# Attention outputs with the values stationary on halves of the array, scores two units ahead, and matmuls that fill two waits, in a transformer kernel on one core

## The chip, the cores and the metric

The kernel runs on one core of a Trainium2 chip. The core has TensorE (PE, a 128 x 128 array that keeps one operand, the stationary, and streams the other, the moving, past it; results go to PSUM), VectorE (DVE), ScalarE (ACT), GpSimd (POOL) and SyncE (SP), which here only issues DMAs. The engines run their own instruction streams and wait for each other by semaphores. The metric is the device time of one execution in microseconds.

## The reference

The program is a chain of transformer layers over 512 tokens of 1024 numbers in fp32. The first layer has two attentions whose outputs are gated and added, then a mixture of 32 experts; two more layers follow and are not touched by the change. The two attentions, cut to what matters:

```
def chunk_causal_attention(q, k, v, scale):          # 8 heads, value width 64 ("MLA")
    s = einsum('bqhd,bkhd->bhqk', qi, k) * scale      # per block of 128 queries
    s = where(mask, s, NEG)
    p = softmax(s)
    return einsum('bhqk,bkhd->bqhd', p, v)            # then @ w_o_a

def indexed_sparse_attention(q, k, v, q_idx, k_idx, w_idx, top_k):   # "DSA", 8 heads of 64
    score = einsum('bqh,bqhk->bqk', wi, relu(logits)) # index scores
    _, sel = top_k(score, 128)                        # keys that a query may see
    s = einsum(...) * 64 ** -0.5                      # only over the selected keys
    return softmax(s) @ v                             # then @ w_o_b
y = sigmoid(g_a) * y_a + sigmoid(g_b) * y_b
```

## The kernel before

**Matmuls in three passes.** All weights are streamed as pieces of up to 512 KB into a ring of six buffers (`wraw`). ACT rounds a piece to its high part (`whi`, L1100), DVE subtracts to get the low part (`wlo`, L1753), and PE multiplies hi x hi, hi x lo and lo x hi (`project_tile`, L2678). A projection tile is the share of one piece for 128 tokens, six matmuls of 512 columns. The activations are held transposed and split as `AT_hi` and `AT_lo`. A chunk accumulates over its pieces in up to four PSUM banks, ACC[0] to ACC[3]; ACT empties them (L1123, L1212) and the next chunk's first tile waits for that (`acc_free`).

**Entry.** The first chunk, cqkv0, has four pieces of two slices of x each. The first matmul of all waits for the whole first piece and the first two slices to be split. ACT scales the emptied result by the root of the mean square of x, which it sums itself (L1145) from a second copy of x that comes by DMA.

**Attention.** `attention_beside` (PE L2757, ACT L1187, DVE L1866) runs 32 units, one head and one block of 128 queries each, with one projection tile of other work beside each unit. A unit has keys up to its own block, so 1 to 4 blocks of 128 keys. Its steps: PE multiplies queries and keys into PSUM (`scores`, L2764); DVE adds the mask and takes the maximum (`maxima`, L1874, negated by L1876); ACT takes the exponential and its sum (`exponentials`, L1201); PE transposes the probabilities (`probs_t`, L2705); DVE copies them to `pt` (L1887) and takes the reciprocal of the sum (L1889); PE multiplies with `pt` stationary and the values moving, 128 x 64 per key block (`output`, L2777); ACT takes the result out of PSUM, scaled by the reciprocal, into a token-major buffer (`out_of_psum`, L1194). The order on PE is written by hand: scores of unit i+1, the projection tile, transposes of unit i, output of unit i−1. In the DSA stage the heads are 64 wide, and the scores of two units use the two halves of the array's rows. In the MLA stage every fourth unit has no tile beside it. After each stage the token-major output is transposed once more ("oa", four groups between the projection tiles that follow; "ob", sixteen transposes at L2950) and split by ACT (L1130) and DVE (L1774) into `AT_hi` and `AT_lo` for the output projection (oa0 and oa1, ob0 and ob1). In the DSA stage DVE also runs rounds of the top-k search for the last query block (L2019, L2020) in the units 2 to 22. The tiles beside the DSA units are those of the gate gb; its sigmoid and DVE's multiplication with y (L2087) follow the stage.

**Gather.** Ahead of the experts, PE waits for the rows that POOL's indirect DMA gathers (`columns`, L3041), then transposes them and starts the first expert's gate and up projections (`gate_up`, L3059).

## Time and profile before

| | before |
|---|---|
| time, median of 3 runs (lowest to highest) | 1885.33 us (1884.79 to 1886.27) |
| profiled execution, own time | 1886.99 us |
| its span on the core | 1885.3 us |
| PE busy | 1855.7 us, 98% |
| DVE busy | 1166.9 us, 62% |
| ACT busy | 1035.0 us, 55% |
| POOL busy | 375.8 us, 20% |
| chain that ended last | PE 77%, DVE 13%, DMA 6% |
| DMA | 263.59 MB, mean 140 GB/s |

The span is the time between the first and the last instruction that the profiler saw. A busy PE is one that has a matmul in flight; successive matmuls overlap, so the cost of one in a row is read from the start of one to the start of the next, not from its own duration. The same matmul of 512 columns follows its predecessor at 0.23 us with the clock at full speed (2.4 GHz) and at 0.43 at half (1.2 GHz). A bracket at the end of a row of a timeline is the time that the engine was idle before, and what released it.

### The profile page before, as it was taken

The numbers are of one execution on the slowest core, as the hardware profiler recorded it, in microseconds if no ns is written. First come the engines' busy times: TensorE is split into PE (matmuls) and PEld (weight loads), VectorE is DVE, ScalarE is ACT, GpSimd is POOL, SyncE is SP. The second block draws the span as 40 slices with busy tenths as digits, with TensorE's granted clock in tenths as the row PEclk, the third lists the DMA queues.
The fourth block names the chain that finished last, engine by engine and source line by source line (L and its number), as shares of the span: only waits on it lengthen the run. The fifth ranks groups of instructions, "written<-read, shape, count | busy, mean of one in ns | idle before, by whom it ended". The sixth has DMA issues, their size and how long they took to land.

```text
span 1885.3 us, 26866 instructions
## 1 busy us (share of the span) xinstructions
PE 1855.7 (98%) x9982; PEld 1610.8 (85%) x9982; DVE 1166.9 (62%) x2459; ACT 1035.0 (55%) x1805; POOL 375.8 (20%) x455
## 2 busy tenths in 40 slices
PE   8999999999999999999999999999999999999998
PEld 8987767788777877789999999999888888888887
DVE  3345387764899999875444554455343645868872
ACT  5654443445687888764545554555443555445441
POOL 2601232010001101132122322133020101412310
PEclk9999999999999999999999999999999999999999
DMA  5411222128699999832233223223335521222131
GB/s 207 152 46 45 68 79 68 45 93 310 236 361 365 374 364 361 318 112 68 84 89 92 81 85 87 88 86 106 100 110 171 178 68 57 78 68 79 57 112 45
DMA packets 84852, 263.59 MB, mean 140 GB/s; under 512 B 9617, under 2 KB 18593, under 8 KB 84465
## 3 DMA queue, kind: packets, MB, share of 16 engines
q1 hardware_dynamic: 75456, 227.64, 35.9%
q0 software_dynamic: 8976, 33.69, 4.7%
q8 instruction: 81, 1.33, 0.3%
q10 hardware_dynamic: 288, 0.53, 0.1%
q14 instruction: 51, 0.41, 0.1%
HBM read 243.44 MB, written 14.16 MB: 137 GB/s over the span
## 4 chain that ended last, share of the span: by engine, by line
PE 77%; DVE 13%; DMA 6%; ACT 2%; issue 1%; POOL 0%; SPq 0%; DVEq 0%; ACTq 0%; POOLq 0%
PE pb L2678 60%; DVE wlo L1753 7%; DMA wraw<-weights 6%; PE pb L2705 5%; PE pb L3303 2%; PE pb L2764 2%; PE pb L2777 2%; PE pb L3193 1%; ACT whi L1100 1%; PE pb L3265 1%; PE pb L2741 1%; PE pb L3206 1%; PE pb L2727 1%; DVE AT_lo L2129 1%; PE pb L3204 1%
## 5 line engine op out<-in xcount | busy, mean ns | idle before, releaser
L2678 PE MATMUL pb<-whi,AT_hi 128*128 128x512 f32 (+4 forms) x1864 | 711.3, 382 | 10.5 <-DVE wlo L1753 8.5
L2678 PE MATMUL pb<-whi,AT_lo 128*128 128x512 f32 (+4 forms) x1864 | 676.2, 363 | 0.0
L1753 DVE TENSOR_TENSOR wlo<-wraw,whi 128x1024 fp32r<-128x1024 f32 (+4 forms) x430 | 494.8, 1165 | 292.5 <-ACT whi L1100 290.4
L2678 PE MATMUL pb<-wlo,AT_hi 128*128 128x512 f32 (+4 forms) x1864 | 674.8, 362 | 0.0
L1100 ACT ACTIVATE whi<-wraw 128x1024 fp32r<-128x1024 f32 (+4 forms) x446 | 440.3, 995 | 342.3 <-PE pb L2678 293.4
L2678 PEld LDWEIGHTS pb<-whi,AT_hi 128*128 128x128 f32 x1864 | 351.9, 189 | 59.7 <-issue 25.7
L2678 PEld LDWEIGHTS pb<-whi,AT_lo 128*128 128x128 f32 x1864 | 351.2, 188 | 39.6
L2678 PEld LDWEIGHTS pb<-wlo,AT_hi 128*128 128x128 f32 x1864 | 352.4, 189 | 33.5 <-issue 2.7
L2705 PE MATMUL pb<-arena 128*128 128x128 f32 (+1 forms) x892 | 132.4, 273 | 2.8 <-DVE AT_lo L1774 0.8
L2705 PEld LDWEIGHTS pb<-arena 128*128 128x128 f32 (+1 forms) x892 | 108.7, 140 | 28.9 <-issue 8.3
L3059 PE MATMUL pb<-whi,AT_hi 128*128 128x512 f32 x256 | 105.5, 412 | 2.6 <-DVE wlo L1753 2.3
L1080 POOL TENSOR_TENSOR arena<-arena 128x256 f32<-128x256 f32 x72 | 68.8, 959 | 178.3 <-ACT arena L1688 160.8
L3059 PE MATMUL pb<-whi,AT_lo 128*128 128x512 f32 x256 | 101.2, 395 | 0.0
L3059 PE MATMUL pb<-wlo,AT_hi 128*128 128x512 f32 x256 | 101.0, 395 | 0.0
L1136 ACT ACTIVATE arena<-pb 128x512 f32<-128x512 f32 (+2 forms) x94 | 58.2, 669 | 43.6 <-PE pb L2705 43.6
L1688 ACT ACTIVATE arena<-arena 128x512 f32<-128x512 f32 x64 | 39.8, 630 | 62.5 <-DVE arena L2542 46.8
L1201 ACT ACTIVATE arena<-arena,small 128x128 f32<-128x128 f32 (+3 forms) x64 | 36.0, 562 | 69.4 <-DVE small L1876 69.3
L1044 POOL TENSOR_TENSOR arena<-arena,small 128x512 f32<-128x512 f32 x8 | 13.4, 1675 | 280.7 <-DVE small L2439 280.7
L2358 DVE CUSTOM_DVE_ANT_0 arena<-pb,arena 128x256 f32<-128x256 f32 (+1 forms) x32 | 12.5, 392 | 86.9 <-PE pb L3193 86.9
L3059 PEld LDWEIGHTS pb<-whi,AT_hi 128*128 128x128 f32 x256 | 48.8, 191 | 17.6 <-DVE wlo L1753 8.3
L2347 DVE COPY arena<-pb 128x512 f32<-128x512 f32 (+1 forms) x32 | 21.0, 656 | 63.7 <-PE pb L2705 63.7
L954 POOL TENSOR_TENSOR wlo<-wraw,whi 128x1024 fp32r<-128x1024 f32 x16 | 38.8, 2423 | 107.2 <-ACT whi L1100 107.2
(364 smaller groups left out, 2627.2 us busy)
## 6 DMA issues: line engine op xcount, KB each, us to landing
wraw<-weights SPq DMA_DIRECT2D x328, 512.0 KB, 5.2
wraw<-weights SPq DMA_DIRECT2D x96, 384.0 KB, 3.1
x_mid<-arena POOLq DMA_DIRECT2D x8, 512.0 KB, 3.5
arena<-weights SPq DMA_DIRECT2D x6, 512.0 KB, 7.1
wraw<-weights SPq DMA_DIRECT2D x8, 336.0 KB, 8.2
arena<-arena SPq DMA_DIRECT2D x32, 65.0 KB, 3.3
arena<-x_t SPq DMA_DIRECT2D x4, 512.0 KB, 6.8
arena<-x SPq DMA_DIRECT2D x4, 512.0 KB, 8.9
```

What stands on the lines that cost most here:

```text
L954: pool.tensor_tensor(w_slot(wlo, p, p % SPL), raw_slot(p), w_slot(whi, p, p % SPL).bitcast(F32), ALU.subtract).then_inc(lo_done[p % SPL], 1)
L1080: pool.tensor_tensor(e2, q2, e2, ALU.mult).then_inc(S("gl_q"), 1)
L1100: act.activation(w_slot(whi, p, p % SPL), raw_slot(p), ACT.Copy).then_inc(hi_done, 1)
L1136: act.activation(dst, src, ACT.Copy, scale=scale).then_inc(tp_free[u % 2], 1)
L1688: act.activation(kq[n % 5], kq[n % 5], ACT.Exp).then_inc(S("gl_x"), 1)
L1753: dve.tensor_tensor(w_slot(wlo, p, p % SPL), raw_slot(p), w_slot(whi, p, p % SPL).bitcast(F32), ALU.subtract).then_inc(lo_done[p % SPL], 1)
L2678: mm = pe.matmul(ACC[bank][:, 0:n], a, b, start=kc == 0 and q == 0, stop=i == c["count"] - 1 and kk == per - 1 and q == 2)
L2705: tr = pe.transpose(TP[u % 2][0:b.shape[1], at:at + P], b, ident)
L2764: pe.matmul(SC[U % 2][:, 0:u["kw"]], u["q"], u["k"], start=True, stop=True).then_inc(att_s, 1)
L2777: mm = pe.matmul(TP[tu % 2][:, 0:u["dv"]], pt[:, P * b:P * b + P], u["v"][b], start=b == 0, stop=b == nb - 1)
L3059: mm = pe.matmul(ACC[n % 2].rearrange("p (w f) -> p w f", w=2), a, b, start=k == 0 and m == 0, stop=k == 7 and m == 2)
L3303: mm = pe.matmul(SC[m % 2][:, c0:c0 + rhs.shape[1]], lhs, rhs, start=True, stop=True)
```

## The change

- **Units in pairs.** Two heads of the same query block follow each other. One output step serves both: for each key block, the values of head 0 are stationary on columns 0 to 63 of the array and those of head 1 on 64 to 127, and the transposed probabilities are moving, 128 columns. The result is the transposed output, which ACT (`pair_hi`) and DVE (`pair_lo`) split straight into `AT_hi` and `AT_lo`. The token-major buffers, the transposes "oa" and "ob" and their splits go away.
- **Normalised before.** Since a query is now a column of the result, ACT scales the probabilities in place by the reciprocal (`normalised`) before PE transposes them.
- **Two units ahead.** Scores, maxima and exponentials of unit i+2 are issued in step i, with four score buffers in the DSA stage too. The DSA pairs of scores come at even i.
- **Tiles.** In the MLA stage the units 9, 17 and 25 have no tile; the stage holds four more tiles of qkvb2 and the loop behind it four steps fewer. In the DSA stage the top-k rounds go with the units 1 to 21, and the first two tiles of ob0 go before the last output.
- **Entry.** The first weight piece comes in two halves, the first on ACT's DMA queue, the second on SP's; the first two slices of x come apart; ACT, DVE and PE work by halves. Four matmuls of zeros of 512 columns go ahead of the first real one.
- **Gather.** Two matmuls of constants go ahead of `columns(0, 0)`.

```diff
@@ scores, outputs and order on PE (attention_beside) @@
                 def probs_t(i):
                     u, U = unit(i), U0 + i
-                    pe.wait_ge(att_p, U + 1)
+                    pe.wait_ge(S("att_n"), U + 1)
...
                 def output(i):
-                    u, U, tu = unit(i), U0 + i, TPU[name] + i
-                    pe.wait_ge(att_c, U + 1)
-                    pt, nb = u["pt"][i % len(u["pt"])], u["kw"] // P
+                    U, tu = U0 + i, TPU[name] + i
+                    nb = unit(i)["kw"] // P
+                    pe.wait_ge(att_c, pt_copies(U))
                     for b in range(nb):
-                        mm = pe.matmul(TP[tu % 2][:, 0:u["dv"]], pt[:, P * b:P * b + P], u["v"][b], start=b == 0, stop=b == nb - 1)
-                    mm.then_inc(att_o, 1)
+                        for side in range(2):
+                            u = unit(i - 1 + side)
+                            mm = pe.matmul(TP[tu % 2][64 * side:64 * side + 64, 0:P], u["v"][b], u["pt"][side][:, P * b:P * b + P],
+                                           start=b == 0, stop=b == nb - 1)
+                            if b == nb - 1:
+                                mm.then_inc(att_o, 1)
...
                 scores(0)
-                if in_pairs:
-                    scores(1)
+                scores(1)
                 for i in range(n + 1):
-                    if not in_pairs and i + 1 < n:
-                        scores(i + 1)
-                    if in_pairs and i % 2 and i + 1 < n:
-                        scores(i + 1)
-                        scores(i + 2)
+                    for ahead in ((i + 2, i + 3) if in_pairs and i % 2 == 0 else () if in_pairs else (i + 2,)):
+                        if ahead < n:
+                            scores(ahead)
+                    for tile in (tiles[i:i + 1] if i < n else tiles[n:]):
+                        if tile:
+                            project_tile(*tile)
+                    if i and i % 2 == 0:
+                        output(i - 1)
                     if i < n:
-                        if tiles[i]:
-                            project_tile(*tiles[i])
                         probs_t(i)
-                    elif len(tiles) > n:
-                        project_tile(*tiles[n])
-                    if i:
-                        output(i - 1)
@@ ACT @@
+                def pair_hi(i):
+                    U, tu = U0 + i, TPU[name] + i
                     act.wait_ge(att_o, U + 1)
+                    act.activation(pair_rows(AT_hi, unit(i)), TP[tu % 2][:, 0:P], ACT.Copy).then_inc(act_hi, 1)
+
+                def normalised(i):
+                    u, U = unit(i), U0 + i
                     act.wait_ge(att_r, U + 1)
-                    act.activation(u["o"], TP[tu % 2][:, 0:u["dv"]], ACT.Copy, scale=att_rl[:, U % 4:U % 4 + 1]
-                                   ).then_inc(tp_free[tu % 2], 1)
+                    s = u["sb"][U % len(u["sb"])][:, 0:u["kw"]]
+                    act.activation(s, s, ACT.Copy, scale=att_rl[:, U % 4:U % 4 + 1]).then_inc(S("att_n"), 1)
...
                 for i in range(n + 1):
                     if i + 1 < n:
-                        exponentials(i + 1)
+                        normalised(i + 1)
+                    if i + 2 < n:
+                        exponentials(i + 2)
...
-                    if i:
-                        out_of_psum(i - 1)
+                    if i and i % 2 == 0:
+                        pair_hi(i - 1)
@@ DVE @@
+                def pair_lo(i):
+                    u, tu = unit(i), TPU[name] + i
+                    los[0] += 1
+                    dve.wait_ge(act_hi, los[0])
+                    dve.tensor_tensor(pair_rows(AT_lo, u), TP[tu % 2][:, 0:P], pair_rows(AT_hi, u).bitcast(F32), ALU.subtract
+                                      ).then_inc(tp_free[tu % 2], 1)
...
                     if i + 1 < n:
-                        maxima(i + 1)
+                        inverse(i + 1)
+                    if i + 2 < n:
+                        maxima(i + 2)
...
+                    if i and i % 2 == 0:
+                        pair_lo(i - 1)
@@ entry on PE @@
-            for i in range(4):
-                pe.wait_ge(S("at_lo"), 2 * i + 2)
+            pe.wait_ge(S("pool_step"), 2)
+            for _ in range(4):
+                pe.matmul(ACC[3], v_a[:, 0, 0:P], v_a[:, 0, :], start=True, stop=True)
+            for kk in range(2):
...
+            for i in range(1, 4):
+                pe.wait_ge(S("at_lo"), 2 * i + 3)
                 project_piece("cqkv0", i)
@@ end of the DSA stage on PE @@
-            attention_beside("dsa", dsa_unit, 32, BESIDE_DSA, in_pairs=True)
...
-                for k in range(4):
-                    tr = pe.transpose(OB_AT[t][:, P * k:P * k + P], o_tokb[:, t, P * k:P * k + P], ident)
-                tr.then_inc(tp_ready, 1)
...
+            attention_beside("dsa", dsa_unit, 32, BESIDE_DSA + [("ob0", 0, 0), ("ob0", 0, 1)], in_pairs=True)
+            for n in range(2, 2 * NT):
+                if n < NT:
+                    ready("dsa", (8 * n + 7,))
+                project_tile("ob0", n // NT, n % NT)
@@ gather on PE @@
+            for _ in range(2):
+                pe.matmul(ACC[3], ones, cmask, start=True, stop=True)
             columns(0, 0)
```

How the order on PE moves is shown at two places. The first is the MLA stage, one pair of units with two and three key blocks. Before (L2705 transposes of probabilities, L2777 outputs, L2764 scores, L2678 a projection tile):

```order
L2678 MATMUL pb<-whi,AT_lo 128x512
L2705 MATMUL pb<-arena 128x128 x3
L2777 MATMUL pb<-arena 128x64 x2
L2764 MATMUL pb<-arena 128x128
L2678 MATMUL pb<-whi,AT_hi 128x512
```

After (L2828 outputs, L2754 transposes, L2813 scores, L2727 a projection tile):

```order
L2727 MATMUL pb<-whi,AT_lo 128x512
L2828 MATMUL pb<-arena 64x128 x4
L2754 MATMUL pb<-arena 128x128 x3
L2813 MATMUL pb<-arena 128x512
L2727 MATMUL pb<-whi,AT_hi 128x512
```

The output stood behind the transposes in every unit and has two matmuls of 64 columns here; now it stands ahead of them in every second unit, with four matmuls of 64 rows and 128 columns, and the scores behind are those of two units later.

The second is DVE in the middle of the DSA stage, one unit of three key blocks with its round of the top-k search, with the semaphores that an instruction waits for. Before (L1887 the copy of the transposed probabilities, L1889 the reciprocal, L2019 and L2020 the round, L1874 and L1876 the maximum of the next unit):

```order
L1887 COPY arena<-pb 128x384 [waits tp_ready,att_o]
L1889 RECIPROCAL small<-small 128x1 [waits att_p]
L2019 MAX small<-arena 128x8
L2020 MATCH_REPLACE arena<-small,arena 128x512 [waits dve_step]
L1874 ISA arena,small<-pb,arena 128x384 [waits att_s,dve_step]
```

After (L1931 the copy, L1915 the subtraction of `pair_lo`, L2071 and L2072 the round, L1909 the reciprocal, L1902 the maximum):

```order
L1931 COPY arena<-pb 128x384 [waits tp_ready,att_o]
L1915 TENSOR_TENSOR AT_lo<-pb,AT_hi 128x128 [waits act_hi]
L2071 MAX small<-arena 128x8
L2072 MATCH_REPLACE arena<-small,arena 128x512 [waits dve_step]
L1909 RECIPROCAL small<-small 128x1 [waits att_p,dve_step]
L1902 ISA arena,small<-pb,arena 128x384 [waits att_s]
```

In every second unit the subtraction, with its wait for ACT, stands ahead of the round, and the reciprocal of the next unit stands behind it, ahead of the maximum.

## Rows read from the trace of the kernel before

**Rows 1.** The page, busy time of each engine over the span:

```profile
PE 1855.7 (98%) x9982; PEld 1610.8 (85%) x9982; DVE 1166.9 (62%) x2459; ACT 1035.0 (55%) x1805; POOL 375.8 (20%) x455
```

**Rows 2.** The waits of PE: waiting line, releaser, us in total, times, longest:

```profile
PE pb L2678 <- DVE wlo L1753: 8.5, 2, 8.3
...
PE pb L3041 <- DMA arena<-x_all,arena: 2.1, 1, 2.1
```

**Rows 3.** Timeline of PE at entry: start, us, engine, line, operation:

```profile
13.48 0.48 PE L2678 MATMUL pb<-whi,AT_hi 128*128 128x336 f32 x1
13.76 0.40 PE L2678 MATMUL pb<-wlo,AT_hi 128*128 128x336 f32 x1
...
25.44 0.31 PE L2678 MATMUL pb<-whi,AT_lo 128*128 128x336 f32 x1
25.59 0.32 PE L2678 MATMUL pb<-whi,AT_hi 128*128 128x336 f32 x1
```

**Rows 4.** Timeline of ACT at entry:

```profile
16.09 1.06 ACT L1145 ACTIVATE arena<-arena 128x1024 f32<-128x1024 f32 x1 [1.79 <-DMA arena<-x]
...
24.83 1.82 ACT L1123 ACTIVATE arena<-pb,small 128x336 f32<-128x336 f32 x4
```

**Rows 5.** Timeline of PE in the MLA attention, five units in:

```profile
119.66 0.60 PE L2705 MATMUL pb<-arena 128*128 128x128 f32 x4
120.10 0.78 PE L2777 MATMUL pb<-arena 128*128 128x64 f32 x6
120.71 0.65 PE L2764 MATMUL pb<-arena 128*128 128x256 f32 x2
...
121.51 1.00 PE L2777 MATMUL pb<-arena 128*128 128x64 f32 x8
122.35 0.86 PE L2764 MATMUL pb<-arena 128*128 128x384 f32 x2
```

**Rows 6.** Timeline of DVE at the start of the MLA and DSA attention:

```profile
110.82 0.29 DVE L1874 CUSTOM_DVE_ANT_0 arena<-pb,arena 128x128 f32<-128x128 f32 x1 [3.27 <-PE pb L2764]
...
298.93 0.15 DVE L1876 TENSOR_SCALAR small<-small 128x1 f32<-128x1 f32 x1
```

**Rows 7.** Timeline of PE in the DSA attention, scores of two heads:

```profile
297.30 0.49 PE L2764 MATMUL pb<-arena 64*128 64x128 f32 x4
297.72 0.50 PE L2678 MATMUL pb<-whi,AT_hi 128*128 128x512 f32 x1
...
371.48 1.13 PE L2764 MATMUL pb<-arena 64*128 64x512 f32 x4
372.54 0.50 PE L2678 MATMUL pb<-whi,AT_hi 128*128 128x512 f32 x1
```

**Rows 8.** Stretches: us, busy time of PE, PEld, DVE, ACT, POOL, granted clock, DMA:

```profile
330.00:345.00 15.00, 14.60 (x80) 10.80 (x79) 13.73 (x43) 8.35 (x22) 4.71 (x2) 1.00 0.12 36
358.92:362.25 3.33, 3.33 (x15) 2.83 (x13) 2.10 (x8) 0.81 (x2) 0.00 (x0) 0.52 0.00 0
489.32:495.00 5.68, 5.68 (x13) 4.43 (x14) 5.58 (x12) 1.43 (x3) 0.00 (x0) 0.50 0.70 230
```

**Rows 9.** Timeline of PE in the DSA attention, the wait for a maximum:

```profile
357.19 1.12 PE L2764 MATMUL pb<-arena 64*128 64x512 f32 x2 [0.96 <-DVE small L1876]
```

**Rows 10.** Timeline of PE at the end of the DSA attention:

```profile
388.54 1.92 PE L2950 MATMUL pb<-arena 128*128 128x128 f32 x16
390.62 0.50 PE L2678 MATMUL pb<-whi,AT_hi 128*128 128x512 f32 x1 [0.16 <-DVE AT_lo L1774]
...
401.62 0.39 PE L2678 MATMUL pb<-whi,AT_hi 128*128 128x512 f32 x1
```

**Rows 11.** Timeline of DVE at the end of the DSA attention:

```profile
399.98 2.53 DVE L2087 TENSOR_TENSOR arena<-pb,arena 128x512 f32<-128x512 f32 x4
```

**Rows 12.** Timeline of DVE behind the gather:

```profile
495.97 1.23 DVE L1753 TENSOR_TENSOR wlo<-wraw,whi 128x1024 fp32r<-128x1024 f32 x1 [0.56 <-ACT whi L1100]
...
500.33 2.36 DVE L1753 TENSOR_TENSOR wlo<-wraw,whi 128x1024 fp32r<-128x1024 f32 x2 [0.46 <-ACT whi L1100]
```

More of the change, by code:

```diff
@@ L380, in copies, with pt_copies @@
             return U if U < AU["dil"] else U - 32
+        def pt_copies(U):
+            return (U + 1) // 2 if U < AU["mat0"] else copies(U) + 1 - 32
         raw_in = [S(f"raw_in{i}") for i in range(RAW)]
@@ L435, in build @@
         assert y_pos + 4096 + 3072 <= n_arena
[L436 removed]
+        s_sb2 = [work2[:, 512 * i:512 * i + 512] for i in (0, 1, 3)] + [view(a0 + 22528, 512)]
         pt2 = [work2[:, 2048:2560], work2[:, 2560:3072]]
@@ L754, in build @@
         left = tiles_of("qkvb0", "qkvb1")[8:]
-        left += [("qkvb2", 0, 0), ("qkvb2", 0, 1)]
-        BESIDE_MLA = [left[i - i // NT] if i % NT or i == 0 else None for i in range(8 * NT)] + left[-1:]
+        left += tiles_of("qkvb2")[:6]
+        BARE = (9, 17, 25)
+        BESIDE_MLA = [None if i in BARE else left[i - sum(b < i for b in BARE)] for i in range(33)]
+        assert len([tile for tile in BESIDE_MLA if tile]) == len(left)
         def mem_pair(l, i):
@@ L853, in _ @@
             for p in RING:
-                if p < 4:
+                if p == 0:
+                    for k in range(2):
+                        sp.dma_start(xT[:, k, :], A["x_t"][0][:, k, :]).then_inc(S("x_first") if k else S("x_in0"), 16)
+                elif p < 4:
                     sp.dma_start(xT[:, 2 * p:2 * p + 2, :], A["x_t"][p]).then_inc(S(f"x_in{p}"), 16)
@@ L908, in _ @@
             link(pool.memset(sqrt_ready, 1.0))
+            link(pool.memset(v_a[:, 0, :], 0.0))
             link(pool.memset(qaT[96:P], 0.0))
@@ L1393, in _ @@
                 after(CH[f"oa{i}"])
+            wait_used(act, "oa1")
             attention_beside("dsa", dsa_unit, 32, BESIDE_DSA,
                              (("gb0", gb[0], (14, 15, 16, 17)), ("gb1", gb[1], (30, 31, 32))), last_feed=False)
-            wait_used(act, "oa1")
-            for t in range(NT):
-                hi("ob", t, AT_hi[:, 8:12, P * t:P * t + P], ob_rows(t))
             wait_acc(act, CH["gb1"], 3)
@@ L2006, in _ @@
                              lambda i: None if i else feed(chunks[CH["qkvb0"]]["first"] + 1 + SPL))
-            for k in range(4):
-                lo("oa", k, AT_lo[:, 8 + k, :], tb("oa", k), AT_hi[:, 8 + k, :])
-            flow("qkvb2")
+            during(CH["qkvb2"], 1)
+            after(CH["qkvb2"])
             ROUNDS = TOPK // 8
@@ L2064, in _ @@
             top_rounds(done, early - done)
-            BESIDE_ROUNDS = sorted(set(range(2, 23)) - set(range(3, 13, 2)))[:ROUNDS]
+            BESIDE_ROUNDS = sorted(set(range(1, 22)) - set(range(3, 13, 2)))[:ROUNDS]
             assert len(BESIDE_ROUNDS) == ROUNDS
@@ L2864, in cq_t @@
                 transposes("cq", k, [cqkv[:, t, P * k:P * k + P] for t in range(NT)])
-            for i in range(4):
-                pe.wait_ge(S("at_lo"), 2 * i + 2)
+            pe.wait_ge(S("pool_step"), 2)
+            for _ in range(4):
+                pe.matmul(ACC[3], v_a[:, 0, 0:P], v_a[:, 0, :], start=True, stop=True)
+            for kk in range(2):
+                if kk == 0:
+                    pe.wait_ge(S("at_lo"), 2)
+                else:
+                    pe.wait_ge(S("at_lo"), 3)
+                    pe.wait_ge(lo_done[0], 1)
+                for t in range(NT):
+                    cols = slice(t * P, t * P + P)
+                    for q, (a, b) in enumerate(PASSES(AT_hi[:, kk, cols], AT_lo[:, kk, cols], first_half(whi, kk), first_half(wlo, kk))):
+                        mm = pe.matmul(ACC[t][:, 0:FIRST], a, b, start=kk == 0 and q == 0, stop=False)
+            mm.then_inc(piece_used, 1)
+            for i in range(1, 4):
+                pe.wait_ge(S("at_lo"), 2 * i + 3)
                 project_piece("cqkv0", i)
@@ L2902, in _ @@
             attention_beside("mla", mla_unit, 32, BESIDE_MLA)
[L2903 to L2913 removed]
+            for s in range(13):
+                if s < 10:
+                    project_tile("qkvb2", (s + 6) // NT, (s + 6) % NT)
+                else:
+                    project_tile(*GA[s - 10])
+                if s < 5:
+                    if s == 0:
                         pe.wait_ge(S("b_rot"), 1)
[L2915 to L2918 removed]
+                    if s < 4:
+                        half = (idx0, idx1)[s // 2]
+                        transposes("qi", s, [half[:, t, P * (s % 2):P * (s % 2) + P] for t in range(NT)])
                     else:
```

111 lines of the change are left out of this document (53 added, 58 removed).

## The prediction

> **What bounds the kernel now.** The page comes first: TensorE (PE) is busy 1855.7 us of a span of 1885.3, VectorE (DVE) 62%, ScalarE (ACT) 55% [rows 1]. So time goes only where PE does less, waits less or runs faster. The list of PE's waits is second: the largest are the start, 8.3 us in one piece, and the gather in front of the experts, 2.1 [rows 2]. The reader is to see how little waiting there is: nearly the whole sum has to come from instructions, and from stretches in which the clock is halved. Third are the timelines of the stretches that the change touches: entry [rows 3, 4], the MLA attention at 110 to 191 us [rows 5, 6], the sparse (DSA) attention at 297 to 390 [rows 6 to 9], its end [rows 10, 11] and the gather [rows 8, 12].
>
> The sum is made against the profiled execution, 1886.99 us (span 1885.3 and 1.7 around it). It lies 1.66 above the median of the runs, 1885.33, so I add the differences to the median. What a measurement of this kernel can tell from no change is about 0.2%, 3.8 us.
>
> **Entry.** The first matmuls follow each other at 0.28 us, as still at 13.48 and 13.76, and later at 0.15, as at 25.44 and 25.59; the first chunk's 96 end there [rows 3]. The record of the clock says nothing there, the spacing does. The fillers need only a memset, so that real work, which halves of the first piece let begin about 1 us sooner, meets the faster pace: the 20 between 8.3 and 13.76, times 0.13, are 2.6, so the first chunk ends 2.6 to 3.6 earlier, near 22.5. But the second chunk's first tile takes the accumulator that ACT empties in the group at 24.83 (four in 1.82, so the first near 25.3), and ACT's chain to it hangs on x, which arrives at 16.09 [rows 4]; the change adds no bandwidth. So the end of the wait stays near 25.35: a gain of 0.25, not of 3. The idle time of some 3 us that replaces the work is new, and the 2.1 us before the gather were followed by a halved clock [rows 2, 8]. Were that so here, 14 matmuls at 0.13 more would cost 1.8. Bounds: −0.25 without the fall, +1.6 with it; an execution in which x comes sooner could gain up to 3. I take **+1.5**, as the row of the gather is the nearest.
>
> **MLA attention.** (a) Outputs. Before, a unit of three blocks takes 0.61 to the next instruction and one of four 0.84 [rows 5], so 0.23 a block, and by that line 0.15 and 0.38 for one and two: 1.98 for the four sizes, 3.96 for the four pairs of a head pair. After, one pair is 2 x blocks instructions on two halves of the columns. No such half shows in this trace; the nearest rows are the scores of the DSA stage, two at once on halves of the array's rows: 0.42 for 128 columns and 1.06 for 512 [rows 7], so 0.213 per 128 columns for the two together and 0.21 beside them for leaving and entering the full array. Ahead of such a pair about 0.1 to 0.2 more may be lost, so I take 0.40 (0.21 to 0.45) for each visit. Ten blocks and four visits are 2.13 + 1.60 = 3.73, against 3.96: −0.23 for each of four head pairs, **−0.9**. With 0.21 a visit it is −4.0; if the two halves do not run together, each block costs 0.213 more, +8.5 − 0.9 = +7.6. (b) The four groups of transposes of the token-major output go, 0.44 each [rows 5]: **−1.8**; the projection tiles between them stay. Their splits (four on ACT, four on DVE) are replaced by 16 small ones each, which I cost at nothing: in that stage PE waits for neither engine; were the cover gone, a 128x128 reading of 0.29 [rows 6] would show 16 times, 4.6. (c) Two units ahead, the third score must wait until DVE has read the first (0.29 and the 0.15 that follows, [rows 6]): **+0.4**. (d) Three units stand without a tile; there the transposes follow the output of the previous pair with only a score between, and wait for ACT's and DVE's reading (two of about 0.29, so 0 to 0.6 each): 0.2 each, **+0.6**. The normalisation of probabilities on ACT lies two units ahead and costs PE nothing; if it came late, ACT's 0.5 us would show in all 32 units. Stage: **−1.7**.
>
> The Trainium skill, page "TensorEngine Tiling (Array Packing)", section "Key Properties", says that changing the tiling mode drains TensorE, which speaks against the change: each pair leaves the full array and comes back. The excess of 0.21 in rows 7 agrees. Without any drain the sum would be 0.40 x 32 = 12.8 lower over both stages.
>
> **DSA attention.** (a) The start: the third and fourth scores need the first two maxima, which DVE, busy with the index scores, finishes at 299.08, while PE went on at 297.72 [rows 6, 7]. PE waits about 1.3 and loses one tile's worth of cover: **+1.2**. (b) Units 0 to 11, mostly one block: before 8 x 0.15 and 4 x 0.38 = 2.7; after, 4 x 0.61 and 2 x 0.83 = 4.1; less the shorter path from outputs to scores in halves, 0.1 for each of four: **+1.0**. (c) Units 12 to 23 carry a round of the top-k search each: DVE is busy 13.73 of 15 us there and PE 14.60 [rows 8], so the two are level. Six pairs each add a subtraction of a 128x128 block, 0.29 by the reading of such a block in rows 6, and wait for ACT to have copied it, queued behind an exponential: 0.2 more on average; 6 x 0.47 = 2.8 on the engine that sets the pace. Against that, the wait of 0.96 at 357.19 and the halved clock behind it (358.92 to 362.25, granted 0.52, so some 1.5 too long, of which I count 0.65 as DVE sets the pace there) fall away with scores two units ahead [rows 8, 9]: −1.6. **+1.2**; +2.8 if the wait comes back. (d) Units 24 to 31, four blocks each, no rounds: 8 x 0.84 = 6.7 against 4 x (0.85 + 0.40) = 5.0; some is taken by the later kept tiles: **−1.5**. (e) The end: sixteen transposes at 388.54 and the wait behind them go, so ob0's eight tiles, now from 390.62 to 401.62 [rows 10], come earlier. What is late next is ob1: its first tile needs the accumulator that DVE's multiplication at 399.98 reads (0.6 of 2.53, [rows 11]). That hangs on a sigmoid behind the last gate tile, and the change leaves its chain. So ob1 starts near 400.6, not at 401.62: **−1.0** of the 2.1 removed; the rest is a new wait. Stage: 1.2 + 1.0 + 1.2 − 1.5 − 1.0 = **+0.9**.
>
> **Gather.** Two matmuls on data at hand fill the wait of 2.1 us. If they hold the clock, the fourteen instructions between 489.32 and 495.00, granted 0.50 [rows 8], go at 0.23 in place of 0.43: 14 x 0.2 = 2.8 on PE. DVE, nearly without pause until then, has four idle times between 495.4 and 500.33, 2.0 us together (first and last in [rows 12]), which is what PE's lead can take from the stage before the weights' splits set the pace again. The fillers cost nothing while they end before the rows arrive (at half clock four passes of 0.43, 1.7). **−1.5** (0 to −2.8).
>
> **Sum**: 1.5 − 1.7 + 0.9 − 1.5 = −0.8, so 1885.33 − 0.8 = **1884.5 us**. The semaphore bookkeeping and the earlier waits of ACT on "uk" and "oa1" are for things long done.
>
> **Rivals.**
> A (forecast): the above, no difference that can be told, 1881 to 1888. Chance 0.45: within 0.2% 0.33, faster 0.09, slower 0.03.
> B (slower): the two column halves do not overlap. 80 blocks over both stages pay 0.213 more, +17; some 3 hides in the stretch of (c) where DVE sets the pace: +14, 1899. It decides as soon as a pair of four blocks takes over 1.5 us. For it: no column half in the trace; against it: row halves run together (0.213 for two, rows 7). Chance 0.15, all slower. The Trainium skill, page "TensorE: Matmul & The Clock Gate", section "Part 3: Packing small matmuls — row/col tiling", says that weight loads overlap running matmuls only where the row group differs, which would make this rival true for columns; the same part gives 2.38 times the speed for three column tiles, which would make it false. No run here shows either.
> C (faster): a visit costs 0.25 or less, since the output's tail is covered by the transposes behind it (32 x 0.15 = −4.8 and up to 0.2 more), the idle time at entry doesn't halve the clock (−1.8), and the waits of (c) are absent (−1.5): −8.5 to −10, 1876. Chance 0.25, all faster.
> D (slower): the new waits (three at the starts, the copies in (c), the wait before ob1) are each followed by a halved clock, as 0.96 at 357.19 was: three more such stretches at 1.8, +5.4, 1890. It decides if PE stands more than about a microsecond at those places. Chance 0.10, all slower.
> E: the fillers don't do what they are for; entry and gather stay as before, −1.7 + 0.9 = −0.8 and up to 0.5 of filler time: 1885. Chance 0.05, within 0.2%.
>
> Faster 0.09 + 0.25 = 0.34; same 0.33 + 0.05 = 0.38; slower 0.03 + 0.15 + 0.10 = 0.28. Range 1876 to 1894: it leaves out most of B and the far end of C; the likeliest's own is 1881 to 1888.
>
> **What would show it.** Entry: matmuls at 0.15 from the start, then a PE wait before the second chunk that ends near 25.3, and its first matmuls at 0.28. MLA: start-to-next of a four-block pair near 1.25, of a one-block pair near 0.6 (1.7 and 0.8 under B; 1.0 and 0.45 under C). DSA: a wait of 1.2 on maxima near 298 to 299; DVE over 90% busy between 330 and 360; a PE wait on DVE before ob1. Gather: no matmul at 0.43 after it. The forecast is wrong if a four-block pair is outside 1.05 to 1.45, or if PE has over 5 us of new waits.

## The result

The changed kernel takes 1894.12 us (median of 6 runs, 1891.64 to 1895.66) against 1885.56 for the kernel before (6 runs, 1884.79 to 1887.32): a ratio of 1.0044, 95% interval 1.0033 to 1.0054. It is 8.6 us slower; forecast were 1884.5 and a range of 1876 to 1894. The profiled execution took 1894.01 us, its span is 1892.3, 7.0 more than before.

The page of the changed kernel, its busy times [beside rows 1], and the list of PE's waits [beside rows 2]:

```profile
PE 1855.1 (98%) x9962; PEld 1589.1 (84%) x9962; DVE 1166.0 (62%) x2484; ACT 1055.7 (56%) x1830; POOL 376.8 (20%) x456
```

```profile
PE pb L2813 <- DVE small L1904: 7.2, 12, 1.0
PE pb L2754 <- DVE AT_lo L1915: 5.2, 6, 1.8
PE pb L2727 <- ACT arena L1140: 3.1, 1, 3.1
...
PE pb L2727 <- DVE arena L2136: 1.5, 1, 1.5
...
PE pb L3092 <- DMA arena<-x_all,arena: 0.2, 1, 0.2
```

PE is as busy as before to 0.6 us. What is new are waits: for maxima (L1904), for the subtraction of pairs (L1915), for the emptying of the first accumulator (L1140), and for the product in front of ob1 (L2136). The 2.1 us at the gather have gone down to 0.2.

Where the time went is read from the start of the same event in the two traces, after minus before. The first score of the MLA attention: 114.51 − 110.40 = +4.1. The first score of the DSA attention: 298.33 − 297.30 = +1.0. The first tile of ob1: 412.90 − 401.62 = +11.3. The gather's first transpose: 497.85 − 486.61 = +11.2. The last matmul of the experts' gate and up projections: 778.94 − 771.62 = +7.3. So the entry costs 4.1, the MLA stage with what follows it gives 3.1, the DSA stage with its end costs 10.3, and the gather with the experts gives 3.9 back.

These are differences of one execution each, and two of them vary from one execution to the next. Four of the profiled kernels have the entry of the changed one as it stands; their first score of the MLA attention starts at 112.90, 113.39, 113.74 and 114.51. And the stretch from the gather's first transpose to the last of these expert matmuls took 285.0 before; it took 281.1 to 286.3 in the thirteen profiled kernels with the fillers at the gather, though its instructions are the same in all of them. So the 3.9 can't be put down to a cause.

**Entry.** Timeline of PE in the changed kernel, then the stretch behind the wait (us, PE busy, granted clock, DMA share, GB/s), and ACT's first sum of squares:

```profile
23.52 0.32 PE L2727 MATMUL pb<-whi,AT_lo 128*128 128x336 f32 x1
26.95 0.62 PE L2727 MATMUL pb<-whi,AT_hi 128*128 128x336 f32 x1 [3.12 <-ACT arena L1140]
27.37 0.48 PE L2727 MATMUL pb<-wlo,AT_hi 128*128 128x336 f32 x1
27.65 0.48 PE L2727 MATMUL pb<-whi,AT_lo 128*128 128x336 f32 x1
```

```profile
26.95:32.90 5.95, 5.95 (x21) 0.50 0.51 154
```

```profile
17.54 1.06 ACT L1162 ACTIVATE arena<-arena 128x1024 f32<-128x1024 f32 x1 [1.78 <-DMA arena<-x]
```

The fillers and the halves did their part: the first chunk ends 2 us sooner (23.52 against 25.44, [rows 3]), less than the 2.6 to 3.6 forecast, as PE waits 1.4 us for the second weight piece. PE then stands 3.12 us. But x, from which the scale of that first chunk is summed, comes 1.45 us later than before (17.54 against 16.09, [rows 4]), so that the second chunk starts at 26.95 instead of 25.59, and it runs at a granted clock of 0.50 for 5.9 us, 20 matmuls at 0.28 apart. In the kernels below with the moved rounds and with the scores at odd steps, which have the same entry and the same wait (3.14 and 3.13), only 11 follow at 0.28. SP's queue of issues shows where x lost its place. Of the changed kernel and, below, of the kernel before, the first issue of x:

```profile
7.18 0.48 SPq L829 DMA_DIRECT2D arena<-x  x1
```

```profile
5.80 0.47 SPq L818 DMA_DIRECT2D arena<-x  x1
```

**Outputs.** Timeline of PE, an output of a pair with two key blocks and one with four, in the DSA stage:

```profile
334.11 0.39 PE L2727 MATMUL pb<-whi,AT_lo 128*128 128x512 f32 x1
334.42 0.66 PE L2828 MATMUL pb<-arena 128*64 128x128 f32 x8
335.02 0.44 PE L2754 MATMUL pb<-arena 128*128 128x128 f32 x2
```

```profile
394.51 0.39 PE L2727 MATMUL pb<-whi,AT_lo 128*128 128x512 f32 x1
394.83 1.10 PE L2828 MATMUL pb<-arena 128*64 128x128 f32 x16
395.86 0.66 PE L2754 MATMUL pb<-arena 128*128 128x128 f32 x4
```

Two blocks take 0.60 us to the next instruction and four 1.03, so 0.215 for a block of both heads. A score of the MLA stage, alone on the full array, lasts 0.60, 0.81 and 1.02 us for two, three and four blocks, so 0.21 for a block by itself: the two halves of the columns run together. Ahead of it 0.31 passes instead of 0.23. A visit costs 0.17 + 0.08 = 0.25, at the low end of what the prediction had from [rows 7] (0.21 to 0.45, 0.40 taken).

**The DSA stage.** DVE, then PE, over one pair of units (4 and 5, one key block each) in the changed kernel:

```profile
311.99 0.29 DVE L1931 COPY arena<-pb 128x128 f32<-128x128 f32 x1 [1.75 <-PE pb L2754]
312.20 0.28 DVE L1915 TENSOR_TENSOR AT_lo<-pb,AT_hi 128x128 fp32r<-128x128 f32 x1
312.40 0.69 DVE L2071 MAX8 small<-arena 128x8 f32<-128x512 f32 x1
...
313.99 0.27 DVE L1902 CUSTOM_DVE_ANT_0 arena<-pb,arena 128x128 f32<-128x128 f32 x1
...
314.30 0.15 DVE L1904 TENSOR_SCALAR small<-small 128x1 f32<-128x1 f32 x1
...
317.52 0.29 DVE L1931 COPY arena<-pb 128x128 f32<-128x128 f32 x1 [1.82 <-PE pb L2754]
```

```profile
313.32 0.70 PE L2813 MATMUL pb<-arena 64*128 64x256 f32 x2
314.51 0.70 PE L2813 MATMUL pb<-arena 64*128 64x256 f32 x2 [0.49 <-DVE small L1904]
315.13 0.50 PE L2727 MATMUL pb<-whi,AT_hi 128*128 128x512 f32 x1
...
316.72 0.44 PE L2828 MATMUL pb<-arena 128*64 128x128 f32 x4
317.09 0.33 PE L2754 MATMUL pb<-arena 128*128 128x128 f32 x1
```

Two copies of even units are 5.53 us apart. In between, DVE copies (311.99), subtracts the pair, runs its round (312.40 to 313.9), and only then takes the maximum, which is done at 314.45. PE's second score waits for it: 0.49 us by the bracket, but the two scores that the halves of the rows should do together now follow each other, 313.32 to 315.13, 1.81 us. Behind them stand the tile, the output and the transposes, and DVE's next copy (317.52) waits 1.82 for those. Each engine waits for the other: a loop. PE's list of waits shows only part of it.

At the end of the rounds PE waits for the subtraction of a pair, and a stretch at the halved clock follows:

```profile
372.80 0.52 PE L2754 MATMUL pb<-arena 128*128 128x128 f32 x3 [1.82 <-DVE AT_lo L1915]
```

```profile
374.25:377.75 3.50, 3.50 (x10) 0.51 0.00 0
```

The kernel before has one such stretch in this stage too [rows 8, 9], so it makes no difference between the two profiles. But it stands behind DVE's copy of unit 23 here and mostly ahead of it there, so even units are compared with even ones. DVE's copy starts later than before by 2.75 us at unit 0, 9.32 at unit 12, 14.90 at unit 24 and 12.5 at units 30 and 31. With 1.0 at the first score and 11.3 at ob1, the stage's 10.3 are 1.7 at the start, 6.6 in units 0 to 11, 5.6 in units 12 to 23, −2.4 in units 24 to 31 and −1.2 at the end.

**Gather.** PE with the fillers (L3140); the expert's matmuls follow at 0.23, none at 0.43 [beside rows 8]:

```profile
495.76 1.88 PE L3140 MATMUL pb<-arena 128*128 128x512 f32 x4
497.85 1.23 PE L3092 MATMUL pb<-arena 128*128 128x128 f32 x8 [0.21 <-DMA arena<-x_all,arena]
...
500.87 0.40 PE L3110 MATMUL pb<-wlo,AT_hi 128*128 128x512 f32 x1
501.10 0.40 PE L3110 MATMUL pb<-whi,AT_lo 128*128 128x512 f32 x1
```

### The profile page after: what moved, and what is told of

It reads as the page before. It is cut to its first block, busy times and chain, and to the rows that moved or that the text cites. A ratio compares the mean times of both kernels' runs of the same rounds, so it can differ in the third digit from the quotient of the medians.

```text
span 1892.3 us, 26814 instructions
## 1 busy us (share of the span) xinstructions
PE 1855.1 (98%) x9962; PEld 1589.1 (84%) x9962; DVE 1166.0 (62%) x2484; ACT 1055.7 (56%) x1830; POOL 376.8 (20%) x456
## 4 chain that ended last, share of the span: by engine, by line
PE 74%; DVE 16%; DMA 5%; ACT 3%; issue 2%; POOL 0%; SPq 0%; DVEq 0%; ACTq 0%; POOLq 0%
PE pb L2727 56%; DVE wlo L1781 7%; PE pb L2754 5%; DMA wraw<-weights 4%; PE pb L3356 2%; PE pb L2813 1%; PE pb L3246 1%; ACT whi L1117 1%; PE pb L3110 1%; DVE arena L2072 1%; PE pb L2828 1%; DVE small L2071 1%; DVE AT_lo L2178 1%; PE pb L3318 1%; PE pb L2790 1%
## 5 line engine op out<-in xcount | busy, mean ns | idle before, releaser
L2727 PE MATMUL pb<-whi,AT_hi 128*128 128x512 f32 (+4 forms) x1856 | 709.9, 383 | 8.1 <-ACT arena L1140 3.1
L2727 PE MATMUL pb<-whi,AT_lo 128*128 128x512 f32 (+4 forms) x1856 | 673.9, 363 | 0.0
L2727 PE MATMUL pb<-wlo,AT_hi 128*128 128x512 f32 (+4 forms) x1856 | 672.8, 362 | 0.0
L2727 PEld LDWEIGHTS pb<-whi,AT_hi 128*128 128x128 f32 x1856 | 350.9, 189 | 58.6 <-issue 19.9
L2727 PEld LDWEIGHTS pb<-whi,AT_lo 128*128 128x128 f32 x1856 | 349.9, 189 | 39.4
L2727 PEld LDWEIGHTS pb<-wlo,AT_hi 128*128 128x128 f32 x1856 | 351.2, 189 | 33.5 <-issue 2.6
L2754 PE MATMUL pb<-arena 128*128 128x128 f32 (+1 forms) x876 | 131.2, 275 | 7.2 <-DVE AT_lo L1915 5.2
L2754 PEld LDWEIGHTS pb<-arena 128*128 128x128 f32 (+1 forms) x876 | 104.4, 140 | 32.6 <-issue 16.5
L2407 DVE CUSTOM_DVE_ANT_0 arena<-pb,arena 128x256 f32<-128x256 f32 (+1 forms) x32 | 12.5, 392 | 86.9 <-PE pb L3246 86.9
L1931 DVE COPY arena<-pb 128x128 f32<-128x128 f32 (+3 forms) x64 | 31.5, 492 | 50.4 <-PE pb L2754 50.2
```

Source lines behind the costliest of these rows:

```text
L1931: dve.tensor_copy(pt[:, 0:u["kw"]], TP[tu % 2][:, 0:u["kw"]]).then_inc(att_c if i % 2 else tp_free[tu % 2], 1)
L2727: mm = pe.matmul(ACC[bank][:, 0:n], a, b, start=kc == 0 and q == 0, stop=i == c["count"] - 1 and kk == per - 1 and q == 2)
L2754: tr = pe.transpose(TP[u % 2][0:b.shape[1], at:at + P], b, ident)
```

## The experiments

Each ratio is to the kernel before, measured on the same chip beside it, with its 95% interval; the medians are in us. "Changed" is the changed kernel, 1894.12, ratio 1.0044. The before kernel's median was 1885.6 to 1885.8 in all of them.

**Scores behind the transposes** (on changed):

```diff
-                    for ahead in ((i + 2, i + 3) if in_pairs and i % 2 == 0 else () if in_pairs else (i + 2,)):
-                        if ahead < n:
-                            scores(ahead)
+                    if not in_pairs and i + 2 < n:
+                        scores(i + 2)
...
                     if i < n:
                         probs_t(i)
+                    if in_pairs and i % 2 == 0:
+                        for ahead in (i + 2, i + 3):
+                            if ahead < n:
+                                scores(ahead)
```

> The changed kernel with one edit on TensorE: in the sparse attention the scores of units i+2 and i+3 are issued behind the transposes of unit i instead of ahead of the projection tile. Theory L (a loop of waits: a pair of scores waits for a maximum that stands on VectorE behind a top-k round, and the next copy that opens the next round stands on TensorE behind those scores, a tile and an output): the second score no longer waits, TensorE's 6.9 us of waits for maxima in that stage fall below 2, a pair of units takes near 5.2 us instead of 6.3, and the time is 5 to 8 us below the changed kernel, 1886 to 1889. Rival T (VectorE's added work per pair, and more visits to halves of the array, set the pace): the same instructions run, so the time stays within 1 us of 1894 and the waits only move.

Measured: 1897.95, 1.0063 [1.0050, 1.0077], 3.8 us more than changed by the medians, with intervals that just overlap. PE's waits in the DSA stage, and two rows of DVE there:

```profile
PE pb L2754 <- DVE AT_lo L1915: 10.7, 13, 2.7
PE pb L2828 <- DVE arena L1931: 5.9, 10, 0.7
```

```profile
338.94 0.56 DVE L1902 CUSTOM_DVE_ANT_0 arena<-pb,arena 128x384 f32<-128x384 f32 x1 [0.37 <-PE pb L2813]
...
341.22 0.29 DVE L1915 TENSOR_TENSOR AT_lo<-pb,AT_hi 128x128 fp32r<-128x128 f32 x1 [1.17 <-ACT AT_hi L1210]
```

The waits for maxima did go, as expected, but the loop closed in another place: the maximum of the next unit (338.94) now waits for the late score, the exponential waits for the maximum, ScalarE's copy of the pair is queued behind the exponential and the emptying of an accumulator, and the subtraction (341.22) waits for that copy 1.17 us with the round behind it. The expectation in numbers failed. That the waits came back elsewhere speaks for a loop, but it doesn't decide.

**Five rounds moved from even to odd units** (on changed):

```diff
-            BESIDE_ROUNDS = sorted(set(range(1, 22)) - set(range(3, 13, 2)))[:ROUNDS]
+            BESIDE_ROUNDS = sorted(set(range(1, 22)) - set(range(2, 12, 2)))[:ROUNDS]
```

> The changed kernel with five of the sixteen top-k rounds moved by one unit, from the even units 2, 4, 6, 8, 10 to the odd units 3, 5, 7, 9, 11; nothing else. Theory L: a round in an even unit lies in the loop (copy of the even unit, round, maximum, second score, tile, output, transposes, next copy), one in an odd unit beside TensorE's part of it. So five times up to 1.5 us leave the loop, bounded by the 3.5 us that TensorE waits in units 0 to 12: 2.5 to 3.5 us less than the changed kernel, near 1891. Rival T: VectorE does the same work in the same stretch, so no change, 1894 within 1.

Measured: 1888.54, 1.0011 [1.0002, 1.0020], 5.6 us less than changed with the same instructions. That refutes rival T in these units. A pair of scores of these units, in this kernel and in PE's timeline:

```profile
310.98 0.70 PE L2813 MATMUL pb<-arena 64*128 64x256 f32 x4
311.62 0.50 PE L2727 MATMUL pb<-whi,AT_hi 128*128 128x512 f32 x1
```

It takes 0.64 us instead of 1.81: 1.17 a pair, 7.0 for the six pairs of units 0 to 11. From DVE's copy of unit 0 to that of unit 12 this kernel takes 26.76 us, the changed one 33.17 and the kernel before 26.60, so nearly all that was lost there is back. My expectation (2.5 to 3.5) had counted only the brackets of the waits, not that the two halves of the rows fell apart.

**The entry of before** (on changed: first piece and first part of x whole, no fillers at entry):

> The changed kernel with the entry of before: whole first piece, whole first part of x, no fillers there. At the first score of the first attention the changed kernel is 4.1 us late. If that is the entry's own cost (data 1.4 us later through more and smaller transfers, and a halved clock after the new wait of 3.1 us), the time falls by 4.1 to 1890. Rival: the lateness is made good downstream, where the stream of weights bounds the experts; then the time changes by less than 1.

Measured: 1890.62, 1.0025 [1.0016, 1.0034]: 3.5 less than changed. The first score of the MLA stage starts at 110.37, as before. The 3.5 rest on the medians: in the profiled execution, at 1894.34 the slowest of eleven, the last expert matmul starts no earlier than in the changed kernel's (779.25 and 778.94).

**Fillers at the gather alone** (on the kernel before):

```diff
+            for _ in range(2):
+                pe.matmul(ACC[3], ones, cmask, start=True, stop=True)
             columns(0, 0)
```

> The kernel before with the two fillers ahead of the gather and nothing else. Between the start of the gather's transposes and the last expert matmul the changed kernel makes good 3.9 us. If the fillers do that by holding the clock, this kernel is 3 to 4 us faster than before, near 1882. By the prediction's own term (VectorE catches up after 2.0 us of idle time) it is 1.5 faster, 1884. If the gain belongs to the changed kernel's lateness (rows that have arrived by then), there is none, 1885.5.

Measured: 1884.64, 0.9991 [0.9982, 1.0000], 1.2 less. Of the three answers the prediction's own term, 1.5, is the nearest, but the interval reaches from 3.4 less to no change. The matmuls behind the fillers keep the full pace, as in every profiled kernel that has them:

```profile
489.20 0.39 PE L3059 MATMUL pb<-wlo,AT_hi 128*128 128x512 f32 x1
489.43 0.40 PE L3059 MATMUL pb<-whi,AT_lo 128*128 128x512 f32 x1
```

So the 3.9 us that the changed kernel makes good behind the gather are hardly the fillers' alone. Whether the stretch absorbs lateness is not shown, as it varies by 5 us between executions of the same instructions. In the DSA stage this kernel's profile has the same wait of 0.96 as [rows 9], and no halved clock behind it.

**Scores at odd steps** (on changed):

```diff
-                    for ahead in ((i + 2, i + 3) if in_pairs and i % 2 == 0 else () if in_pairs else (i + 2,)):
+                    for ahead in ((i + 2, i + 3) if in_pairs and i % 2 else () if in_pairs and i else (i + 2,)):
```

> The changed kernel with the pairs of scores of the sparse attention issued at odd i (i+2 and i+3, and unit 2 alone at the start) instead of at even i; the instructions are the same. Theory L, as it stands after moving five rounds gave back 5.6 us: the loop runs through the units of the parity at which the pair of scores is issued. In an odd step there is no output and no subtraction of a pair, so the loop is about 0.9 us shorter, and the six rounds of units 1 to 10 lie but for one in even units, outside it. Expected: a pair in units 0 to 11 near 5.0 us instead of 6.2, in 12 to 21 near 5.8 (VectorE's own work), 8 to 10 us below the changed kernel, 1884 to 1886. Rival P (every order two units ahead closes a loop, now through ScalarE's copy of the pair queued behind an exponential, as in the kernel with the scores behind the transposes): waits move to the subtraction of pairs, and the time stays at 1892 or above.

Measured: 1887.33, 1.0009 [1.0000, 1.0017], 6.8 less than changed. Theory L holds in sign and nearly in size (8 to 10 expected), rival P does not. PE's waits in the stage:

```profile
PE pb L2813 <- DVE small L1904: 3.7, 3, 2.5
```

Three waits are left of eleven, but one of them is 2.5 us long.

**The same with the entry of before:**

> The same, and the entry of before (no halves, no fillers there); the fillers at the gather stay. If the two effects add, 3.5 us less than with the scores at odd steps alone: 1881 to 1882, 4 us below the kernel before. If the lateness at entry is made good elsewhere, the same as with the scores alone.

Measured: 1884.50, 0.9994 [0.9985, 1.0003]: 2.8 less than without; the two add to within the intervals. The long wait, in PE's and in DVE's timeline:

```profile
360.03 1.12 PE L2792 MATMUL pb<-arena 64*128 64x512 f32 x2 [2.48 <-DVE small L1891]
```

```profile
355.92 1.23 DVE L1768 TENSOR_TENSOR wlo<-wraw,whi 128x1024 fp32r<-128x1024 f32 x1 [1.24 <-ACT whi L1111]
...
358.57 0.43 DVE L2053 TENSOR_SCALAR arena<-arena 128x512 f32<-128x512 f32 x1
...
359.11 0.67 DVE L1889 CUSTOM_DVE_ANT_0 arena<-pb,arena 128x512 f32<-128x512 f32 x1
```

In front of the last round stands the splitting of a weight piece, behind it the mask, and then the maximum.

**The last round one unit earlier** (on that kernel):

```diff
-            BESIDE_ROUNDS = sorted(set(range(1, 22)) - set(range(3, 13, 2)))[:ROUNDS]
+            BESIDE_ROUNDS = sorted(set(range(0, 21)) - set(range(3, 13, 2)))[:ROUNDS]
```

> The kernel with scores at odd steps and the entry of before, and now the round of unit 21 moved to unit 0, so that the last round (with the mask built behind it) ends one unit earlier. There, one score waits 2.48 us for a maximum behind the splitting of a weight piece, the last round and the mask, and the clock is halved behind it. If that wait is the rest of what this stage loses, 2.5 to 3.3 us less: 1881 to 1882, 0.2% below the kernel before. If the splitting in front of the round is what is late, the wait stays at its place with 1 us or more, and the time at 1883 to 1884.5.

Measured: 1882.36, 0.9980 [0.9971, 0.9990], 2.1 less than the run without the move; the two intervals overlap, so this size is not shown. The waits for maxima in the stage fall from 3.7 to 2.1, of which 1.0 is the one at the start:

```profile
PE pb L2792 <- DVE small L1891: 2.1, 3, 1.0
```

**Units without a tile at even places** (on that kernel):

```diff
-        BARE = (9, 17, 25)
+        BARE = (8, 16, 24)
```

> The same, and the three units without a tile in the first attention are 8, 16 and 24 instead of 9, 17 and 25. At the odd ones TensorE waits three times 0.7 to 1.0 us for the pair's subtraction; at the even ones a tile lies between the output and the transposes that need its bank, but the output follows the previous unit's copy with only a score between. If the first wait is dearer, 1 to 2 us less than the kernel before it; if the copy is as late, no change.

Measured: 1881.03, 0.9978 [0.9968, 0.9988]. 1.3 less, but the two intervals overlap; this size is not shown. The trace speaks for the second answer: PE waits 2.5 us in that attention for copies and subtractions, 2.7 without the edit, and the DSA stage starts 0.2 sooner. The kernel as a whole is 4.8 us faster than the one before.

**Whole first piece, fillers kept** (on changed):

> The changed kernel with the first piece and the first part of x whole again; the four fillers at entry stay. Undoing the whole entry gave 3.5 us. If the halves cost their 1.4 us by delaying all later data and the new wait with its halved clock the rest, this kernel is 1.4 us faster than the changed one, 1892.5, the second chunk starts near 25.4 instead of 26.95 and still at half pace. If the halves cost all, it is 3.5 faster, 1890.5.

Measured: 1891.14, 1.0031 [1.0019, 1.0042], 3.0 less, between the two answers and nearer the second.

```profile
25.41 0.62 PE L2707 MATMUL pb<-whi,AT_hi 128*128 128x336 f32 x1 [2.32 <-ACT arena L1135]
```

```profile
25.40:28.50 3.10, 3.09 (x11) 0.50 0.76 233
```

The second chunk starts near 25.4, as the first answer said, and the halved clock lasts 3.2 us instead of 5.9. That a longer wait has a longer stretch at half pace behind it is not shown: the same wait of 3.1 was followed by 11 matmuls at 0.28 in two kernels and by 20 in two others.

**Seven fillers in the wait behind the first chunk** (on changed):

> The changed kernel with seven more matmuls of zeros (512 columns, into a bank that is not in use yet) behind the first chunk, where TensorE waits 3.1 us. If the halved clock behind that wait is what costs the rest of the entry, the second chunk's matmuls follow at 0.15 from the start and the time falls by 1.8, to 1892. If the clock costs nothing there since the second chunk waits for weights anyway, no change, 1894.

Measured: 1895.09, 1.0040 [1.0027, 1.0053], no change.

```profile
23.57 6.17 PE L2933 MATMUL pb<-arena 128*128 128x512 f32 x14
...
29.73 0.32 PE L2727 MATMUL pb<-wlo,AT_hi 128*128 128x336 f32 x1
29.89 0.32 PE L2727 MATMUL pb<-whi,AT_lo 128*128 128x336 f32 x1
```

This run was badly sized: seven fillers take 5.6 us and end 2.2 after the wait would have. The matmuls behind them go at 0.16, and the MLA stage starts where it did in the changed kernel (114.37 and 114.51). So the full clock is worth about the 2.2 that the fillers overran.

**Whole first piece, and three fillers in that wait** (on changed):

> The changed kernel with the first piece whole, four fillers at entry, and three more in the 2.3 us wait behind the first chunk. Without these three, the kernel with whole pieces (1891.1) has the second chunk's first twelve matmuls at 0.28. If the clock is what is left of the entry's cost, they follow at 0.15 and the time is 1.4 to 1.8 less than that kernel, 1889.5, level with the entry of before. If PE then waits for weights anyway, 1891.

Measured: 1890.40, 1.0025 [1.0015, 1.0035]. The MLA stage starts at 110.37, 1.4 before the kernel without these three (111.80): in the trace as expected. In the time it is 0.7, inside the intervals. Fillers and whole pieces only come back to the entry of before; they win nothing over it.

**First part of x whole, the piece in halves** (on changed):

> The changed kernel with the first part of x as one transfer again; the first weight piece stays in halves on two queues, the fillers stay. In the changed kernel the issue queue has one transfer more before x and reaches x at 7.18 us instead of 5.80, and the sums of squares begin at 17.54 instead of 16.09. If the number of issues on that queue is what delays x, it is back to the number of before, the sums begin near 16.1, the second chunk near 25.5, and the time falls by 1.4 to 3, to 1891 to 1892.5. If the halved weight rows do it (more, smaller packets), the sums still begin after 17 and the time stays at 1894.

Measured: 1893.86, 1.0042 [1.0028, 1.0056].

```profile
5.84 0.45 SPq L829 DMA_DIRECT2D arena<-x  x1
```

```profile
16.16 1.06 ACT L1159 ACTIVATE arena<-arena 128x1024 f32<-128x1024 f32 x1 [1.79 <-DMA arena<-x]
```

The mechanism was as the first answer had it: with one issue fewer, x is issued at 5.84, the sums begin at 16.16 and the second chunk at 25.55. The wait ahead of that chunk is 2.97 us, and 20 matmuls follow at 0.28. The time was as the second had it. The MLA stage starts 1.3 sooner than in the changed kernel, the gather 1.2, and behind the experts nothing of it is left. Where it went stays open: 1.3 us is less than the 5 by which the stretch through the experts differs between executions of the same instructions. The entry of before keeps its gain in the medians, not in its profiled execution.

## Why the prediction was wrong

- **DSA, units 0 to 11 (term b, +1.0).** Here it failed most: the changed kernel falls 6.6 us behind. The prediction costed more and longer PE instructions, and weighed waits only at the start and in units 12 to 23. It did not follow the circle that two engines with fixed orders close: copy, round, maximum, score, tile, output, transposes, copy. The order rows that it showed had both links: the round ahead of the maximum on DVE, the tile and the output ahead of the transposes on PE. Moving five rounds by one unit, or the scores by one step, gave 5.6 and 6.8 back.
- **DSA, units 12 to 23 (term c, +1.2).** 5.6. It was costed as throughput of DVE, but DVE is idle more than before there: busy 12.29 of 15 us between 339 and 354, about where those units stand now, against 13.73 in [rows 8]; the sign named, over 90% between 330 and 360, is missed with 23.29 of 30. The wait that [rows 9] show and the halved clock behind it were to go; five waits of the loop (0.39 to 0.71) and the 1.82 for a subtraction, with a halved clock behind it, took their place. With the scores at odd steps and the last round one unit earlier, the way from the copy of unit 12 to that of unit 24 is down from 43.8 us to 40.5 (38.2 before).
- **DSA, start (term a, +1.2) and units 24 to 31 (term d, −1.5).** 1.7 and −2.4: right in sign, each 0.5 to 0.9 off.
- **Entry (+1.5).** 4.1 in the trace of the changed kernel, 3.5 in time. "The change adds no bandwidth" was right and not enough: it adds issues ahead of x, and x came 1.45 later. The fall of the clock was foreseen and sized by the gather's fourteen matmuls, 1.8; it held for 20 in this execution, 20 x 0.13 = 2.6, and for 11 in two others with the same entry, 1.4.
- **MLA (−1.7).** −3.1 with the steps that follow. The mechanism was right; the visit to halves of the columns was mis-sized, 0.25 and not 0.40. 16 x 0.15 = 2.4 less, and 2.1 more for waits for the subtraction (2.7 in four waits, 0.6 in three forecast), would give −2.0; the other 1.1 is not traced. Rival B, halves that do not overlap, has no support: it was on the right side of the result for a reason that did not occur. Rival C had the price of a visit right, and the waits and the clock that it left out both came.
- **The end of the stage (−1.0).** −1.2, as it said: ob1 waits for L2136, 1.5 us, without a fall of the clock.
- **Gather (−1.5).** −1.2 alone on the kernel before, with an interval from −3.4 to 0: in line with the forecast, but no change is not ruled out. The forecast that no matmul goes at 0.43 behind it held.
- **Rival D** asked for new waits of about a microsecond followed by a halved clock, +5.4. The waits came. Of the places it named, the clock fell behind one, the 1.82 us wait for a subtraction, and the kernel before had such a stretch in that stage as well; behind the waits at the starts of the two attentions and before ob1 it stayed. So what the new waits cost is mostly the waiting and the halves of the rows falling apart.
- **Its own signs** said the same: a four-block pair takes 1.03, outside 1.05 to 1.45, and PE has about 17 us of new waits, not 5.
- The Trainium skill's rule on drains, page "TensorEngine Tiling (Array Packing)", section "Key Properties", agrees with the 0.25 of a visit. The Trainium skill's page "TensorE: Matmul & The Clock Gate", section "Part 3: Packing small matmuls — row/col tiling", gives 2.38 times the speed for three column tiles; here two column halves with 0.215 for a block of both heads run together, which agrees. What the Trainium skill's section says of weight loads, by which rival B would have been true, is not borne out by the trace: the sixteen loads of the four-block pair, 0.136 us each, are done in 0.86 us beside its matmuls.

## What to carry to other kernels

Where an edit issues work further ahead on engines with fixed orders, follow one full turn of the dependencies through every queue, with the times of the rows, and compare its length with the busiest engine's work per turn; a stage can lose 10 us while no engine is fuller. Long work that is nobody's input for now (a top-k round, the split of a weight piece) belongs in the step whose copy is not on that turn. And where one transfer is made into two at the head of a queue, look for what is queued behind it.

## What the runs showed of the hardware

Two matmuls on the two halves of the array's columns ran together: 0.215 us per block of 128 moving columns in fp32 for both, the same as the 0.213 for two halves of the rows. Two scores on halves of the rows that one wait separates take 1.81 us where together they take 0.64.

What the granted clock did behind a wait of PE differed from one profiled execution to the next, with the same instructions around it. Behind the 1.82 us for a subtraction it fell to 0.50 in five of the seven profiled kernels that have this wait, for 3 to 4 us, and stayed at 1.00 in two. Behind the 0.96 of [rows 9] it fell in the kernel before and stayed in the one with the fillers at the gather. From the 2.48 with the scores at odd steps on, it was 0.50 for about 6.7 us in one kernel and 3.4 in the other. So a halved stretch in one profile gives what it cost that execution, and no price of the wait.
